# A decoder layer: opening and gate chunks in another order, one output bank for stick breaking, a third bank for side work

**Profile.** How to read it: one execution, slowest core, us unless ns; L and a number is a source line. 1 busy time by engine, 2 the same in 40 slices (tenths; PEclk the granted TensorE clock), 3 DMA queues, 4 the chain that set the end, 5 groups by cost and what they waited for, 6 DMA issues and landing times.

```text
span 3002.1 us, 48436 instructions; the slowest of 8 cores (2994.5 to 3002.1 us)
## 1 busy us (share of the span) xinstructions
PE 2739.4 (91%) x15304; PEld 1370.8 (46%) x15600; DVE 1311.6 (44%) x2318; ACT 1691.6 (56%) x2575; POOL 484.7 (16%) x463
## 2 busy tenths in 40 slices
PE   5879798888887879889999999999999999999998
PEld 2333332322333333323344444444666666666665
DVE  5565544543456454453353333335433333433433
ACT  2367798899857789889973333333333332333332
POOL 1101011000010101001124444444110100100100
PEclk9999999999999999999999999999999999999999
DMA  6735375232353525224674222226521121121110
GB/s 138 151 75 99 70 114 95 53 67 50 84 98 93 105 57 86 56 52 70 102 158 135 85 89 88 86 81 209 186 71 36 37 71 36 37 71 36 50 43 29
DMA packets 148639, 251.52 MB, mean 84 GB/s; under 512 B 42736, under 2 KB 82800, under 8 KB 146352
## 3 DMA queue, kind: packets, MB, share of 16 engines
q0 software_dynamic: 56272, 103.01, 20.8%
q1 hardware_dynamic: 92128, 145.41, 15.4%
HBM read 266.56 MB, written 72.22 MB: 113 GB/s over the span
## 4 chain that ended last, share of the span: by engine, by line
PE 74%; ACT 10%; issue 9%; DVE 6%; DMA 1%; DVEq 0%; POOL 0%; ACTq 0%; SPq 0%; POOLq 0%; another core or an unknown queue 0%
PE ps L1852 15%; PE ps L1883 14%; PE ps L1543 9%; PE ps L454 7%; PE ps L1547 5%; PE ps L1528 4%; PE ps L677 3%; PE ps L648 3%; ACT t_ef L862 3%; PE ps L694 3%; PE ps L690 2%; ACT t_aT L842 2%; PE ps L638 2%; ACT t_scr L854 2%; PE ps L668 2%
## 5 line engine op out<-in xcount | busy, mean ns | idle before, releaser
L1852 PE MATMUL ps<-t_h2T,t_wup 128*128 128x256 bf16 x4096 | 522.8, 273 | 0.0
L1912 ACT ACTIVATE t_rl<-ps 128x256 bf16<-128x256 f32 x512 | 194.2, 383 | 579.8 <-PE ps L1852 561.3
L1883 PE MATMUL ps<-t_wdn,t_uT 128*128 128x512 bf16 x1917 | 496.8, 379 | 5.8
L1852 PEld LDWEIGHTS ps<-t_h2T,t_wup 128*128 128x128 bf16 x4096 | 400.4, 98 | 145.5
L1982 DVE TENSOR_TENSOR t_uT<-t_rl 128x256 bf16<-128x256 bf16 x512 | 219.0, 435 | 562.1 <-ACT t_rl L1912 555.0
L454 PE MATMUL ps<-t_hT,t_wch 128*128 128x512 bf16 (+1 forms) x1361 | 342.6, 379 | 26.9 <-DVE t_kk L1022 9.0
L862 ACT ACTIVATE t_ef<-ps 128x1024 f32<-128x1024 f32 (+2 forms) x320 | 288.8, 903 | 122.6 <-PE ps L642 70.2
L1543 PE MATMUL ps<-t_hTc,t_wg 128*128 128x512 bf16 x1319 | 315.0, 379 | 1.3
L1587 ACT ACTIVATE t_gt<-ps,t_cols 128x512 f32<-128x512 f32 x168 | 115.3, 687 | 353.7 <-PE ps L1543 352.9
L842 ACT ACTIVATE t_aT<-ps 128x1024 bf16<-128x1024 f32 (+2 forms) x320 | 289.1, 903 | 29.1 <-PE ps L694 29.1
L854 ACT ACTIVATE t_scr<-t_ef 128x1024 bf16<-128x1024 f32 (+2 forms) x320 | 299.2, 935 | 0.0
(11 more groups left out here) (174 smaller groups left out, 3084.0 us busy)
## 6 DMA issues: line engine op xcount, KB each, us to landing
t_wch<-w POOLq DMA_DIRECT2D x132, 256.0 KB, 4.6
t_rx<-x SPq DMA_DIRECT2D x32, 512.0 KB, 7.1
out<-t_rx SPq DMA_DIRECT2D x32, 512.0 KB, 3.4
t_x<-out SPq DMA_DIRECT2D x16, 1024.0 KB, 5.5
out<-t_x SPq DMA_DIRECT2D x15, 1024.0 KB, 4.0
t_og<-oscr SPq DMA_DIRECT2D x8, 1536.0 KB, 10.5
hscr<-t_hT SPq DMA_DIRECT2D x8, 1024.0 KB, 3.9
wupscr<-wup POOLq DMA_DIRECT2D x16, 512.0 KB, 7.2
```

The source lines that it names most:

```text
L1852: m = e.matmul(ps[:, slot, 0:UT], wup[f // 4][:, k, (f % 4) * 128:(f % 4 + 1) * 128], h2T[n % 2][:, k, :], start=k == 0, stop=k == 7)
L1883: m = e.matmul(ps[:, 4 + z, :], uT[j % NU_T][:, tb * 128:(tb + 1) * 128], wdn[f // 4][:, f % 4, half * 512:(half + 1) * 512], start=f == 0 ...
```

**Starting point.**

| what | value |
|---|---|
| time, median | 3006.52 us |
| lowest time | 3003.82 us |
| profiled execution | 3003.8 us, its slowest core's span 3002.1 us |
| granted TensorE clock, mean | 0.993 to 0.995 of full speed on the 8 cores |
| TensorE busy | 2739.4 us, 91% of the span |
| ScalarE busy | 1691.6 us, 56% |
| VectorE busy | 1311.6 us, 44% |
| chain that ended last | TensorE 74%, ScalarE 10%, issue 9%, VectorE 6%, DMA 1% |

**Reference program.**

```python
proj = jnp.einsum('bsd,de->bse', rms_norm(x, ln_mix_pre), w_in)
c_q, c_kv, k_r, sb_qkv, q_m, gate_logits = jnp.split(proj, IN_SPLITS, axis=-1)
# (A) latent attention: low-rank queries and keys, then causal softmax
q = einsum(rms_norm(c_q, q_norm), w_uq); k_nope = einsum(rms_norm(c_kv, kv_norm), w_uk)
v_mla = einsum(rms_norm(c_kv, kv_norm), w_uv)
# (B) stick breaking, strictly causal
z = jnp.einsum('bqhd,bkhd->bhqk', qb, kb) * scale
log_keep = jnp.where(strict, jax.nn.log_sigmoid(-z), 0.0)
rev_incl = lax.cumsum(log_keep, axis=3, reverse=True)
...
a = jnp.where(strict, jnp.exp(jax.nn.log_sigmoid(z) + rev_excl), 0.0)
o_sb = jnp.einsum('bhqk,bkhd->bqhd', a, vb)
# (M) softmax attention into 256 memory tokens, mem normalised and projected by w_mem_kv
# all three:
gates = jax.nn.sigmoid(gate_logits + b_gate)
merged = sum(gates[:, :, i] * einsum(o, w_branch_out[i]) for i, o in enumerate((o_mla, o_sb, o_mem)))
x = x + rms_norm(merged @ w_out, ln_mix_post)
x = x + rms_norm(jnp.square(jax.nn.relu(rms_norm(x, ln_mlp_pre) @ w_mlp_up)) @ w_mlp_down, ln_mlp_post)
```

**Change tried.**

- In the opening the constant matrices are transferred first, the transposes of group 1 are spread between the projections of group 0, the normalising and transposing of the first memory rows moves from the first weave into the opening (with a tile of its own, `hTm`), and positions, memory tiles and the stores of the transposed rows are issued in another order.
- In stick breaking all head pairs write their output to bank 4, and bank 5 is a third bank for side work from the second unit of a group until two units before the memory heads.
- In the last group the first three gate chunks are computed between the low-rank keys, ahead of the last low-rank queries; the early projections are spread more finely between the low-rank products.
- A cap (`MOST`) limits the side matmuls that one stick-breaking step may take.

```diff
@@ -250,6 +250,7 @@
     hm = at("hm", [128, 2, 1024], BF16, 116.25)
     hx = at("hx", [128, 4, 1024], BF16, 138.25)
     hT1 = at("hT1", [128, 8, TG], BF16, 166.25)
+    hTm = at("hTm", [128, 8, 256], BF16, 120.25)
     xm = [at("xm%d" % i, [128, 1024], F32, 196.25 + 4 * i) for i in range(2)]
     xx = [at("xx%d" % i, [128, 1024], F32, a) for i, a in enumerate((120.25, 124.25, 128.25, 47.25))]
 
@@ -262,7 +263,8 @@
     hn = scr
     xs = [x[:] for x in xs01] + [ef[i].rearrange("p a t -> p (a t)") for i in range(2)]
 
-    pj = Ring(nc, c["sems"], "pj", 2)
+    pj = Ring(nc, c["sems"], "pj", 3)
+    SIDE = (6, 7, 5)
     s_h0 = sem(nc, c["sems"], "s_h0")
     s_posis = [sem(nc, c["sems"], "s_posis%d" % i) for i in range(2)]
     s_sines, s_sst, s_csl = (sem(nc, c["sems"], n) for n in ("s_sines", "s_sst", "s_csl"))
@@ -311,7 +313,7 @@
     for u in U:
         of0.append(tuple(cnt))
         if u[0] == "sb" and u[6]:
-            cnt[u[2] % 2] += 1
+            cnt[0] += 1
         if u[0] != "sb" and u[6]:
             cnt[0] += 1
             cnt[1] += 1
@@ -364,6 +366,9 @@
             if 0 < n < NQ - 1:
                 for j in EARLY:
                     yield ("pj", n + 1, j), d["w1"][j]
+            if n == NQ - 1:
+                for j in range(3):
+                    yield ("gt", j), d["wg"][j]
             for i, j in enumerate((2, 5, 7)):
                 yield ("uq", n, j), d["wlow"][2 + i]
             if n == 0:
@@ -375,7 +380,7 @@
                 if (n + 1) % NG == 0:
                     for j in range(4):
                         yield ("mk", (n + 1) // NG, j), d["wmk"][j]
-        for j in range(24):
+        for j in range(3, 24):
             yield ("gt", j), d["wg"][j]
 
     WORDER = {key: i for i, (key, _) in enumerate(chunks())}
@@ -389,6 +394,7 @@
 
     WHOLE = 228
     FIRST = 20
+    MOST = [99, 12, 7, 6]
     LATER = [48, 0, 0, 0]
 
     def place(n):
@@ -416,6 +422,8 @@
 
     def rows_of(key):
 
+        if key in (("m", 0), ("mk", 0), ("mv", 0)):
+            return hTm
         return hT1 if key in (("pj", 1), ("v", 1), ("x", 1)) else hT
 
     def hn_last_turned(n):
@@ -425,6 +433,8 @@
     def tensor(e):
         nbank = 0
         complete = 0
+        third = True
+        used = [0, 0, 0]
 
         def finished(inst):
             nonlocal complete
@@ -433,8 +443,10 @@
 
         def take_bank(key, frees=1):
             nonlocal nbank
-            slot, need = pj.take(key, nbank % 2, frees=frees)
+            slot = min(range(3 if third else 2), key=lambda s: used[s])
             nbank += 1
+            used[slot] = nbank
+            slot, need = pj.take(key, slot, frees=frees)
             if key[0] in ("sumq", "sumkv"):
                 by_act.add(pj.fills)
             wait(e, pj.free[slot], need)
@@ -451,7 +463,7 @@
                 if k == 0:
                     slot = take_bank(key, frees)
                     e.wait_ge(s_w[wi % NW], 16 * (wi // NW + 1))
-                i = e.matmul(ps[:, 6 + slot, 0:ncols], wch[wi % NW][:, k, :], rows_of(key[0:2])[:, k, 0:ncols], start=k == 0, stop=k == 7)
+                i = e.matmul(ps[:, SIDE[slot], 0:ncols], wch[wi % NW][:, k, :], rows_of(key[0:2])[:, k, 0:ncols], start=k == 0, stop=k == 7)
             finished(i)
 
         def rows(key, tb):
...
@@ -502,11 +514,17 @@
                     yield from rows(("v", n), tb)
 
         def opening():
-            yield from project(0, [0, 1, 2, 6, 7])
-            yield from turn(("x", 1), 4, 2, None)
+            yield from project(0, [0, 1, 2])
+            yield from turn(("x", 1), 4, 2, None, [0])
+            yield from project(0, [6])
+            yield from turn(("x", 1), 4, 2, None, [1])
+            yield from project(0, [7])
+            yield from turn(("x", 1), 4, 2, None, [2, 3])
             yield from project(1, [6, 7])
             for n, j in OPENING:
                 yield from project(n, [j])
+                if (n, j) in ((1, 15), (1, 16)):
+                    yield from turn(("m", 0), 2, 4, None, [j - 15])
             yield from project(0, [5])
             for tb in range(4):
                 yield from rows(("v", 1), tb)
@@ -536,21 +554,30 @@
                                                   wuv[:, 4 * k:4 * k + 4, :].rearrange("p a b -> p (a b)")) for k in range(2)])
 
         def low_rank(n):
-            js = [[j] if 0 < n < NQ - 1 else [] for j in EARLY]
+
+            def between(k):
+                if 0 < n < NQ - 1:
+                    yield from project(n + 1, EARLY[k:k + 1])
+                if (n, k) == (NQ - 1, 0):
+                    e.wait_ge(s_h0, 16)
+                if n == NQ - 1 and k < 3:
+                    yield from chunk(("gt", k), TG)
+
             yield from low_keys(n, (0,))
-            yield from project(n + 1, js[0])
-            yield from low_keys(n, (1, 2))
-            yield from project(n + 1, js[1])
+            yield from between(0)
+            yield from low_keys(n, (1,))
+            yield from between(1)
+            yield from low_keys(n, (2,))
+            yield from between(2)
             yield from low_keys(n, (3,))
+            yield from between(3)
             yield from low_rotary(n)
             if n:
                 yield from low_values(n, (0,))
-                yield from project(n + 1, js[2])
+                yield from between(4)
                 yield from low_values(n, (1, 2))
-                yield from project(n + 1, js[3])
+                yield from between(5)
                 yield from low_values(n, (3,))
-                yield from project(n + 1, js[4])
-                yield from project(n + 1, js[5])
 
         def low_queries(n):
             if n:
@@ -566,16 +593,16 @@
                     pieces.append((w[t][:, o, :], cq[:, k, :]))
                 yield from small(("uq", n, j), pieces)
 
-        def turn(key, ntb, nk, at):
-
-            for kp in range(8 // nk):
+        def turn(key, ntb, nk, at, kps=None):
+
+            for kp in kps or range(8 // nk):
                 yield ("mm", 1) if at is None else ("at", at + 2 * kp)
                 e.wait_ge(s_hn, tiles0[PI[key] + 1])
                 slot = take_bank(("tr", key[0], key[1], kp))
                 for kk in range(nk):
                     for tb in range(ntb):
                         k = nk * kp + kk
-                        i = e.transpose(out=pst[:, 6 + slot, (kk * ntb + tb) * 128:(kk * ntb + tb + 1) * 128],
+                        i = e.transpose(out=pst[:, SIDE[slot], (kk * ntb + tb) * 128:(kk * ntb + tb + 1) * 128],
                                         in_=hn_of(key)[:, tb, k * 128:(k + 1) * 128], identity=ident)
                 finished(i)
 
...
@@ -608,9 +633,7 @@
             if 0 <= n < NQ - 2:
                 yield from turn(("x", n + 2), 4, 2, place(n) + 10)
             if n == NQ - 1:
-                yield ("mm", 0)
-                e.wait_ge(s_h0, 16)
-                for j in range(24):
+                for j in range(3, 24):
                     yield from chunk(("gt", j), TG)
 
         def scores(i):
@@ -658,14 +681,16 @@
             a = aT_of(i)
             ks = (n - g + kb // 4) % NSLOT
             if opens:
-                for o in range(2):
-                    if kind != "sb" or o == hp % 2 or hp == 0:
-                        wait(e, s_of[o], of0[i][o])
+                wait(e, s_of[0], of0[i][0])
+                if kind != "sb":
+                    wait(e, s_of[1], of0[i][1])
+                if kind == "mem":
+                    wait(e, pj.free[2], pj.frees[2])
             e.wait_ge(s_a, i + 1)
             if kind == "sb":
                 for i2 in range(2):
                     hd = 2 * hp + i2
-                    m = e.matmul(ps[64 * i2:64 * i2 + 64, 4 + hp % 2, c0:TG], sbv[ks][:, kb % 4, hd * 64:(hd + 1) * 64],
+                    m = e.matmul(ps[64 * i2:64 * i2 + 64, 4, c0:TG], sbv[ks][:, kb % 4, hd * 64:(hd + 1) * 64],
                                  a[:, i2, c0:TG], start=opens, stop=closes, skip_group_check=True)
             elif kind == "mem":
                 for mt in range(2):
@@ -717,6 +742,9 @@
             if i < 0:
                 by_step[i] = complete
                 continue
+            third = first[(n, "unit")] < i < after_sb[n] - 2
+            if i == first[(n, "unit")] + 1:
+                wait(e, s_of[1], of0[i][1])
             whole = 164 if m == 0 else WHOLE - LATER[m % NG] if m + 1 < NQ else 233
             ahead = min(FIRST, 4 * (i + 3 - first[(m, "unit")])) if m else 0
             if i < after_sb[m]:
@@ -728,6 +756,8 @@
                     spent = max(spent, whole - 4)
                 quota = whole + 3 * (i - after_sb[m] + 1)
 
+            given = spent
+
             def ready(need):
                 nonlocal spent
                 if need[0] == "at":
@@ -738,7 +768,7 @@
                     return need[1] <= by_step[i - 1]
                 if need[1] and pj.fills - 1 in by_act and pj.fills - 1 > by_step[i - 1]:
```

(116 more changed lines are left out.)

1 line of the change is left out of this document (removed).

**Predicted.** The prediction took TensorE starving on loads to bound the opening and ScalarE to set the pace in stick breaking. Opening -8, eviction waits -8, smoothing -1, bank handovers +4 sum to -13 us: 3006.5 to 2993.5 us, range 2977 to 3008.

**Outcome.** The edit saved 1.4% of the run time.

The changed kernel took 2963.62 us as a median, against 3005.96 us for the kernel before (four executions; the 3006.52 us above are the median of the first three). The ratio is 0.9861 with a 95% interval of 0.9839 to 0.9883, so the kernel became 42 us faster, where 13 us had been forecast. In some executions the cores of one die showed a lower granted clock and took longer; the ratios and means here leave them out, except that one such execution counts in the ratio of the kernel with the former opening, and they leave the kernel with the bank change alone a single execution, so no ratio, and two profiles with cores 4 to 7 only.

The account below looks back on a forecast made before the run.

Parts of the forecast that it names:

- The frame: In stick breaking ScalarE sets the pace, busy 48.56 of 50 us, and TensorE waits for it; no work removed elsewhere.
- The price of the eviction waits: Third side bank removes small waits for evictions, as 8.9 and 6.1 us for key and query copies; about 8 us gained.
- The order was priced at 1 us: Caps per step and three gate chunks among the last low-rank work smooth TensorE's queue: 1 us gained.
- The opening was forecast 8 us shorter: Opening: constants issued earlier gain 5 us, a shorter weight stall 3 us; 8 us less together.
- the 5 us from the constants: Opening: constants issued ahead of the x tiles shrink a wait of 8.81 us to about 4 us, 5 us gained.
- The 3 us from a shorter stall on weights: Opening, at 77 us: the 12.79 us weight-chunk stall, called shared bandwidth, holds the memory turn and shrinks by 3 us.
- the transposes of group 1 spread between the projections: Opening: the second rows' turns are spread between projections; no size of its own within the 8 us less.
- The memory turn: The turn for memory leaves the first weave for the opening, where the 12.79 us stall can hold it; no separate size.
- The handover of the single output bank: Stick breaking: head pairs share one output bank, so 24 times the next pair's first values wait for a copy; 4 us lost.
- The strongest case for slower: Early loads delay opening weights 10 us, 24 handovers cost 0.7 us each: 17 us against 9 gained, 3025 us.

**Why the gain was three times the forecast.**

The main cause of the measured outcome is that TensorE's side work holds up far less the scores and sums that ScalarE waits for in stick breaking. Side work is projections, low-rank products and transposes, handed out between the units of attention. Two parts of the change do this. With the third side bank and the single output bank alone the end of the last group's attention moved from 1534.2 to 1502.2 us, and with the finer low-rank order and the early gate chunks alone to 1512.5 us; with the whole change it came at 1492.6 us. In whole times the bank change alone brought the lowest from 3006.55 to 2984.28 us (one execution), the order alone gave a ratio of 0.9938, 19 us, and the whole change gained 42 us. From group 1 on the two are about equal, 19.0 and 19.5 us alone and 32.7 us together; the bank change gains more in the opening and group 0. Taken out of the changed kernel they cost about 20 and 11 us, less than they gain alone, as each also removes part of what the other removes.

- **The frame held.** The prediction said that ScalarE sets the pace in stick breaking and that the change removes no work. In group 7's stick breaking ScalarE was busy 150.4 of 156.3 us after the change, and its total busy time moved by 2 us of 1690.
- **The price of the eviction waits was a step that failed.** The prediction took two rows of TensorE's waits for copies out of the side banks, 8.9 and 6.1 us, halved them because ScalarE would hide the rest, and so counted 8 us. The waits of all side matmuls for copies in the same view add up to 28 us, so the amount was read too small. The share was too small as well. With the bank change alone these waits fell by some 25 us from group 1 to group 7 (28.7 to 4.0 us on core 5), and these groups became 19.0 us shorter: about three quarters reached the end and not a half. In the stretch from the end of group 4's stick breaking to the end of group 7 it was 9.0 of some 13 us. So part of the waits was hidden after all, though less than supposed; why this part and no other stays open.
- **The order was priced at 1 us, and this is the term that missed most.** The prediction called the cap and the three gate chunks a smoothing worth 1 us and had nothing for the finer spread of the early projections. The cap is indeed worth nothing on top of the rest (2967.06 us without it, ratio 0.9859). The order is not: alone it gained 19 us, and with the former one back 11 us were lost. What was overlooked is that a quota that builds up while side work is barred is spent in one burst: in group 7 of the kernel before, 20 query matmuls in one step of 7.64 us, where a full step is 2.77 us. The list of waits for scores had it as its longest entry, 4.5 us on ScalarE; it was 3.0 us with the bank change alone and 0.7 us after the whole change. The runs do not separate the finer spreading from the early gate chunks. With the former order group 7 ended 13.8 us later, and on core 5 the stretches from group 6's memory heads to the end of group 7's stick breaking, where the chunks act, were 3.5 us longer (1.9 and 1.6 us), so most of it should belong to the spreading; that was not run by itself.
- **The opening was forecast 8 us shorter and became 2.5 us longer.** Of the 5 us from the constants the first transpose shows 1.4 us: it starts at 18.2 instead of 19.6 us in the mean over cores. The profiled core before, with 23.18 us, was the worst of the eight, and the price was read from it. The 3 us from a shorter stall on weights could hardly come: the 12.79 us in the chain of waits are the time of a transfer, TensorE waited only 3.1 us for weights in the whole opening of that core, and the mean over the cores went from 2.6 to 3.0 us. The loss came from a step the prediction had as a gain, the transposes of group 1 spread between the projections. They now stand behind 24 matmuls instead of 40, while VectorE has the rows scaled hardly earlier (35.0 instead of 36.1 us), as their loads now wait for all of the first group. So TensorE waits 7.6 us instead of 2.4 us for them in the mean. How much of this is the order and how much the late loads was not run apart. The bank change hid part of it: with the former opening and the bank change stick breaking started at 106.0 us, in the kernel before, with the same opening, at 110.4 us.
- **The memory turn was right in kind.** It left the first group: stick breaking and the rest of that group were 2.1 and 1.0 us shorter with the new opening than with the former. The net of the new opening is a loss of 4.1 us at the end of group 7. Of the first group's own gain of 11.6 us most comes from the bank change, which alone gave 3.8 + 3.9 us.
- **The handover of the single output bank was charged 4 us and cost nothing that shows.** The values of stick breaking are not in the changed kernel's list of waits for copies. A kernel with one output bank and two side banks and one with two and two took 628.4 and 629.1 us for the same stretch.
- **The strongest case for slower did not come about.** It supposed that early loads would delay the opening's weights by 10 us and that each handover of the output bank would cost 0.7 us, 3025 us in all. TensorE's waits for weights in the opening grew by 0.4 us in the mean, and the handovers did not show. The opening did lose, but by the wait for the second group's rows.
- **The misses partly cancel.** The opening missed by 10.5 us in the direction of slower, which cancelled part of what the waits, the order and the handovers missed in the other.

The Trainium skill, in "Perfetto Trace Analysis", section "Tensor Engine Instruction (MATMUL, LD_WEIGHTS)", has TensorE with a limited reorder that can pull weight loads ahead of matmuls, and the end of its instructions estimated. No fence here shows a weight load. The matmuls keep the program's order in every step shown: the scores stand behind the side matmuls of that step, 1317.51 us behind 1316.64 us. The steps are measured from start to start, so the estimated ends do not enter them.

**What to carry to other kernels.**

Where one engine feeds a nearly full one in program order, add up all hold-ups of the feeder and not the largest rows, and expect most of them to reach the end: here three quarters did. Look also for the longest single wait of the full engine, as it marked a burst here. A quota of side work that keeps growing while nothing may run wants filler ahead of the bar or a cap behind it. With three side banks and the coarse order, the cap took 2.2 us off group 7's stick breaking (160.1 to 157.9 us); the finer order brought it to 156.3 us, with the cap or without. Before pricing a start-up wait, read it on all cores, and read a transfer's time on the chain apart from the engine's own idle time. Before moving work forward, check that what it reads comes forward too.

**What was not expected of the hardware.**

Most steady stretches repeat to 0.1 or 0.2 us between cores and between kernels whose order is the same there: stick breaking of group 7 was 156.2 or 156.3 us in the changed kernel and in each kernel with the finer order, whether with two or three side banks, and on every core read. Group 4's stick breaking, the first of the second sequence, does not: it took 37.6 to 41.9 us over the cores of the changed kernel. The opening spreads instead: its length ran from 107.2 to 116.4 us over the eight cores of one execution of the changed kernel. A few us in the opening are therefore read from means over cores; a few tenths in a stretch that repeats can be read from a single one.
